# Hybrid decoder layer on eight cores: rotated keys transposed by DMA in place of TensorE and a VectorE copy

### What does this kernel compute?

```python
D_MODEL = 1024; BATCH = 8; SEQ = 2048; RET_HEADS = 4; RET_DK = 128; RET_DV = 256; CHUNK = 128
...
def retention_chunkwise(q, k, v):          # q, k: (B, S, H, dk) rotary applied; v: (B, S, H, dv)
    ...
    scores = jnp.einsum('bnihd,bnjhd->bnhij', q, k) * decay[None, None]
    inner = jnp.einsum('bnhij,bnjhe->bnihe', scores, v)
    kv = jnp.einsum('bnjhd,bnjhe,hj->nbhde', k, v, k_decay)       # state contribution: k^T v
    def step(state, kv_c):
        return chunk_decay * state + kv_c, state
    _, prev = lax.scan(step, init, kv)
    cross = jnp.einsum('bnihd,bnhde->bnihe', q, prev) * q_decay[None, None, :, :, None]
    return (inner + cross).reshape(B, S, H, dv)
...
def reference(...):                         # per layer
    x = x + 0.5 * swiglu(rmsnorm(x, ffn1_norm), ffn1_w1, ffn1_w3, ffn1_w2)
    h = rmsnorm(x, mix_norm)                # mixers: retention and RG-LRU on the same h
    ...
    x = x + merged @ w_out
    x = x + cross_attention(rmsnorm(x, xattn_norm), mem)
    x = x + 0.5 * swiglu(rmsnorm(x, ffn2_norm), ffn2_w1, ffn2_w3, ffn2_w2)
    return rmsnorm(x, final_norm)
```

### What does the change do?

The four TensorE transposes of a block and VectorE's copy out of PSUM go. In their place the SyncE queue issues two DMA transposes for a block, one for each head of the pair, from QK to KT. KT has two places, used by turns, and its four pieces are laid out by head and then by half, so the state product indexes them so. The transposes no longer take a PSUM bank. `MARGIN["pe"]` goes from 200 to 500 ns, so the whole program is scheduled anew.

```diff
-MARGIN = {"pe": 200.0}
+MARGIN = {"pe": 500.0}
...
-    KT = seq("KT", BF16, 512)
+    KT = seq("KT", BF16, 2 * 512)
...
             if d < 7:
-                b = bkm.next()
-                bv = banks[b][:, :].bitcast(BF16)
-                ks = [qt(2), qt(3)]
-
-                def fkt(e, bv=bv):
-                    ins = None
-                    for j in range(2):
-                        for h in range(2):
-                            ins = e.transpose(bv[:, (j * 2 + h) * 128:(j * 2 + h + 1) * 128],
-                                              ks[h].ap[:, o + j * 128:o + (j + 1) * 128], identb.ap)
-                    return ins
-                P.add("pe", fkt, reads=ks[0].hs + ks[1].hs + identb.hs, writes=[hbk[b]], cost=4 * 64)
-                kt = KT.v()
-                if KT_DVE:
-                    dve(lambda e, bv=bv: e.tensor_copy(kt.ap, bv[:, 0:512]), [hbk[b]], kt.hs, 512, 0.6)
-                else:
-                    act(kt.ap, bv[:, 0:512], AF.Copy, [hbk[b]], kt.hs, 512)
+                kt = KT.v((d % 2) * 512, 512)
+                for h in range(2):
+                    src = qt(2 + h)
+                    dst = KT.v((d % 2) * 512 + h * 256, 2, 128)
+                    P.add("sp", lambda e, src=src, dst=dst: e.dma_start_transpose(out=dst.ap, in_=src.ap[:, o:o + 256]),
+                          reads=src.hs, writes=dst.hs, cost=400, dma=128 * 256 * 2)
...
-                            ins = e.matmul(..., kt.ap[:, (j * 2 + h) * 128:(j * 2 + h + 1) * 128],
+                            ins = e.matmul(..., kt.ap[:, (h * 2 + j) * 128:(h * 2 + j + 1) * 128],
```

More of the change, by code:

```diff
@@ L1513, in fkv @@
                         for h in range(2):
-                            ins = e.matmul(banks[SBANK][:, h * 256:(h + 1) * 256], kt.ap[:, (j * 2 + h) * 128:(j * 2 + h + 1) * 128],
+                            ins = e.matmul(banks[SBANK][:, h * 256:(h + 1) * 256], kt.ap[:, (h * 2 + j) * 128:(h * 2 + j + 1) * 128],
                                            vss[j].ap[:, h * 256:(h + 1) * 256], start=(d == 0 and j == 0 and h == 0), stop=True,
```

### What does the profiler show before the change?

The page is one execution under the profiler, slowest core; times in us unless marked ns, Lnnn a source line. Parts: engine busy times, 40 slices in busy tenths (PEclk is TensorE's granted clock), DMA queues, the critical chain, the costliest instruction groups (busy, mean ns, idle before and its releaser), DMA issues.

```text
span 1706.0 us, 23838 instructions; the slowest of 8 cores (1702.1 to 1706.0 us)
## 1 busy us (share of the span) xinstructions
PE 1663.0 (97%) x8060; PEld 797.7 (47%) x8218; DVE 931.0 (55%) x1513; ACT 685.9 (40%) x1074; POOL 322.6 (19%) x341
## 2 busy tenths in 40 slices
PE   5999999999999999999999999999999999999997
PEld 3544445455444544444545444444444444444444
DVE  4678453223579776556676433668753222423456
ACT  4531111112247768676777733445330111011144
POOL 1111002011002554434335453100000000000000
PEclk9999999999999999999999999999999999999999
DMA  8944476155584322313201773752331222220022
GB/s 169 197 66 78 120 149 94 26 87 102 148 193 112 65 42 58 64 38 58 61 22 38 186 149 111 184 131 49 52 50 25 50 38 34 41 38 13 7 99 99
DMA packets 77621, 142.65 MB, mean 84 GB/s; under 512 B 22592, under 2 KB 45120, under 8 KB 72768
## 3 DMA queue, kind: packets, MB, share of 16 engines
q0 software_dynamic: 25344, 62.40, 24.3%
q1 hardware_dynamic: 52160, 78.73, 15.1%
HBM read 165.74 MB, written 33.55 MB: 117 GB/s over the span
## 4 chain that ended last, share of the span: by engine, by line
PE 91%; DVE 3%; DMA 2%; issue 2%; ACT 1%; POOL 0%; DVEq 0%; SPq 0%; ACTq 0%; POOLq 0%
PE bank L758 89%; DMA X<-x 1%; DMA W<-f_w 1%; DVE XC L1315 1%; PE bank L1482 0%; PE bank L1485 0%; DVE hT L995 0%; ACT MU L774 0%; DVE T L1393 0%; DVE T L1391 0%; DVE SG L1498 0%; PE bank L1514 0%; DVE SG L1406 0%; POOL ATP L1528 0%; DVE X L995 0%
## 5 line engine op out<-in xcount | busy, mean ns | idle before, releaser
L758 PE MATMUL bank<-hT,W 128*128 128x512 bf16 (+1 forms) x2857 | 615.9, 373 | 5.7 <-DVE hT L995 1.8
L758 PEld LDWEIGHTS bank<-hT,W 128*128 128x128 bf16 x2912 | 286.1, 98 | 324.9 <-issue 3.3
L774 ACT ACTIVATE STMP<-bank 128x512 f32<-128x512 f32 (+1 forms) x182 | 105.5, 582 | 538.7 <-PE bank L758 517.5
L758 PE MATMUL bank<-HID,W 128*128 128x512 bf16 (+1 forms) x1417 | 310.6, 373 | 2.6 <-DVE HID L1081 1.0
L1099 DVE SCALAR_TENSOR_TENSOR X<-bank,X 128x512 f32<-128x512 f32 (+1 forms) x264 | 176.7, 673 | 189.9 <-PE bank L758 189.4
L1081 DVE TENSOR_TENSOR HID<-bank,STMP 128x512 bf16<-128x512 f32 (+1 forms) x182 | 120.5, 671 | 247.9 <-PE bank L758 242.8
L758 PEld LDWEIGHTS bank<-HID,W 128*128 128x128 bf16 x1448 | 141.4, 98 | 161.4 <-issue 1.8
L788 POOL DMA_DIRECT2D W<-f_w x88 | 47.1, 547 | 739.2 <-PE bank L758 570.1
L774 ACT ACTIVATE SQN<-X 128x1024 bf16<-128x1024 f32 (+2 forms) x100 | 86.5, 883 | 132.6 <-DVE X L1099 57.2
L758 PE MATMUL bank<-hT,GW 128*128 128x512 bf16 x497 | 117.5, 379 | 2.9 <-DVE T L1393 2.1
L758 PE MATMUL bank<-hT,LW 128*128 128x512 bf16 x501 | 117.6, 379 | 0.9 <-DVE SG L1406 0.3
(11 more groups left out here) (161 smaller groups left out, 1755.9 us busy)
## 6 DMA issues: line engine op xcount, KB each, us to landing
W<-f_w POOLq DMA_DIRECT2D x44, 512.0 KB, 6.8
W<-f_w POOLq DMA_DIRECT2D x44, 256.0 KB, 9.3
park<-X SPq DMA_DIRECT2D x8, 1024.0 KB, 7.2
gate_scr<-GU SPq DMA_DIRECT2D x64, 128.0 KB, 1.9
GIN<-gate_scr SPq DMA_DIRECT2D x8, 1024.0 KB, 11.4
X<-park SPq DMA_DIRECT2D x8, 1024.0 KB, 14.5
X<-x SPq DMA_DIRECT2D x7, 1024.0 KB, 11.7
out<-X SPq DMA_DIRECT2D x12, 512.0 KB, 3.0
```

The costliest lines, as they stand in the source:

```text
L758: ins = e.matmul(out_ap, l, r, start=(start and i == 0), stop=(stop and i == n - 1), skip_group_check=skip)
L774: P.add("act", lambda e: e.activation(out, in_, func, **kw), reads=reads, writes=writes, cost=act_cost(n, nap), tab=tab)
```

### What were the times without the change?

| | |
|---|---|
| Time, median of 3 runs | 1708.27 us (1708.21 to 1708.96) |
| Profiled execution, its own time | 1707.91 us |
| Span in the profile (slowest core; all cores 1702.1 to 1706.0) | 1706.0 us |
| PE (TensorE) busy | 1663.0 us, 97% |
| DVE (VectorE) busy | 931.0 us, 55% |
| ACT (ScalarE) busy | 685.9 us, 40% |
| POOL (GpSimd) busy | 322.6 us, 19% |
| Share of the chain that ended last | PE 91%, DVE 3%, DMA 2%, issue 2%, ACT 1% |
| 530 to 760 us: PE, DVE busy; DMA share | 225.80, 156.33 us; 0.26 |
| 760 to 1000 us: PE, DVE busy; DMA share | 238.68, 147.03 us; 0.33 |
| VectorE's copies into KT | 14, 417 ns each |
| Granted clock of TensorE, each stretch | 1.00 |

### Faster or slower?

Change in run time: -0.15%.

The changed kernel takes 1705.79 us (median), the kernel before 1708.32 us, each run 19 times in alternation. The ratio is 0.9985, with a 95% interval of 0.9978 to 0.9991. So it is faster by 0.15%, 2.5 us.

A forecast was written before the change was run, and what follows sets the result against it. The prediction took TensorE to bound the kernel where the change acts. From 1708.3 us it took off 4 for the transposes, added 1 for DMA waits and took off 1 more: about 1704 us, range 1698 to 1711.

The forecast's parts named there:

- 1 us for TensorE waiting on transposed keys: At the state products: DMA transposes that queue behind weight and gate traffic cost 1 us of waits.
- The mis-sized step: In TensorE's queue: removing 14 groups of four transposes saves 3.1 us, at most 5.5 us; the sum took 4 us.
- its last 1 us: Last term of the sum 1708.3 - 4 + 1 - 1: 1 us taken off, no place in the kernel named.
- the higher margin: Whole program's new order, outside the start: wins back at most the 2.1 and 1.8 us waits; zero, plus or minus 3 us.
- the removed copies: On VectorE: 14 copies of 0.417 us go, 5.8 us in all, off the path, so the end gains nearly nothing.
- The strongest rival of the prediction: At the state products: slowed DMA transposes make 7 of 14 wait, 10 us, so about 1714 us; no separate chance given.
- about 3.7 us from issue to product: At the state products: the scheduler allows about 3.7 us from issue, so nearly all DMA transposes land in time.

The follow-up runs named there:

- run 19: Not a follow-up run: the words say each kernel was run 19 times in alternation, changed 1705.79 us, before 1708.32 us, ratio 0.9985.

### Why the kernel became faster by 2.5 us, and where the prediction was right or wrong

**The main cause.** TensorE is the engine that bounds this kernel, and 56 transposes left its queue. Each costs it 56 ns: when all of them were done three times over in the kernel before, with the order of every engine unchanged, twelve in a row took 0.67 us. The 112 more took 5.8 us of TensorE's time outside waits, 52 ns each, and made the kernel 5.5 us slower (3.4 to 7.5). So 56 of them are 2.9 to 3.1 us, and the time that TensorE spends outside waits fell by 3.2 us from before to after (mean of the eight cores). Putting 56 unused transposes back on TensorE, in the changed kernel's own order and with the keys still coming by DMA, took 2.95 us of TensorE's time, 53 ns each, and took the gain away: the ratio to the kernel before was 0.9998 (0.9989 to 1.0008), against 0.9985 for the changed kernel. So all the rest of the edit together, the new order with it, is worth nothing that can be told from zero (-1.9 to +1.4 us). The Trainium skill, in "TensorE: Matmul & The Clock Gate", section "Wait — 56ns, not 53.3ns?", states 55.6 ns from start to start for matmuls of 128 columns at full clock; the trace agrees, with 56 ns for these transposes.

**Why not the full 3.1 us.** The prediction had allowed 1 us for TensorE waiting on transposed keys behind other DMA traffic. The 1 us came, but not there. The changed kernel's trace names no wait on those keys: the DMA transposes landed after 2.5 us in the median, 5.5 us at worst on the slowest core and 6.9 us on any. The new order has small waits in other places, for instance 0.5 us on GpSimd's cast for the RG-LRU, and over the cores the waits outside the start went from 7.2 to 8.2 us. Idle time at the start was 19.5 and 19.9 us, less of a difference than from core to core. That gives -3.2 + 1.0 + 0.4 = -1.8 us for the mean span of the profiled executions; the measured times fell by 2.5 us, the ratio's interval being 1.5 to 3.8 us.

**The mis-sized step.** The prediction said 1704 us, 1698 to 1711, because TensorE bounds the mixers and work off its queue comes off the end; that mechanism held, and 1705.8 us is in the range. The sum took 4 us for the transposes, between 3.1 us (from the next product's start, 0.22 us for a group of four) and 5.5 us (from the drawn length). The first was the right one: 12 transposes, each drawn 219 ns long, started 56 ns apart, so the drawn length is mostly overlapped by the next matmuls. The sum was 1708.3 - 4 + 1 - 1, and its last 1 us has no source in the text, which took the higher margin as zero. With 3.1 in place of 4 and without that term it gives 1706.2 us, near the 1705.8 us measured; the prediction's own rows would have said so. This also bears on the chances. The largest, 0.55, stood on "faster by over 0.2%", and the measured gain was 0.15%, which was given 0.30: with 3.1 us less 1 us of waits, "within 0.2%" would have been the likeliest.

**VectorE.** The claim that the removed copies (5.8 us of VectorE's time) buy nothing was not tested by a run of its own. It agrees with the run in which 56 unused transposes were put back on TensorE: there VectorE still makes no copies, and the gain was gone all the same.

**The higher margin.** The prediction took it as zero, plus or minus 3 us. In the order that the changed kernel got, that fits, but by luck: as a statement on the edit it was too narrow, and nothing in the prediction told this order from the worse ones. The margin alone, with TensorE's transposes kept, made the kernel 0.84% slower (14 us), and the DMA transposes alone, at the old margin, made it 0.24% slower (4 us) instead of faster. At a margin between the two, the version with TensorE's transposes was 0.31% slower than before, the one with DMA transposes 0.35%. In all four, TensorE waited 4 to 9 us longer than before, in single waits of 1 to 5 us on operands that have little to do with the change: a tail weight that lands late, a result of ScalarE or VectorE. Keys that came late by DMA cost up to 1.0 us in one of them, 0.5 us in the mean of its cores.

**A second price** was paid in the dearest of these orders, that of the run with only the margin raised. After its 4.6 us wait the granted clock was 0.50, that is 1.2 instead of 2.4 GHz, and a group of eight matmuls took 3.57 us instead of 1.89. After the wait of 3.3 us the next 16 matmuls lost another 2.9 us. Over that run's cores the mean granted clock was 0.996 to 0.997, against 0.998 for the kernel before in the same session, which is about 3 us by an estimate from those clocks. A wait doesn't always cost this: at the margin of 350 ns and with TensorE's transposes, eight matmuls took 3.45 us after a wait of 2.37 us on one core, but 1.89 us after the same wait on another, where it was 2.61 us long; why they differ stays open. The Trainium skill, on the same page, section "What's actually happening", says that the clock of TensorE has a half rate besides the full one, and is gated by how busy the engine has been; the trace agrees, with 0.50 right after the 4.6 us wait and 1.00 before it and 8 us later.

**The strongest rival of the prediction** was that the DMA transposes, slowed by other traffic, would hold up half of the state products, for 1714 us. It did not happen in any of the three orders with DMA transposes: there was 1.0 us of such waits at most on any core, in the run at the old margin, and none that the profile shows in the changed kernel. The prediction read about 3.7 us from issue to product out of the scheduler's table, but in the order that came out 12 of the 14 products started about 7 us or more after their keys had landed. Only the first and the fifth were close, by 0.3 to 2.2 us on the eight cores, so there the escape was narrow. That the second place of the tile was needed for this was not tried.

**What stays open.** The runs show that, beside the 3 us of the transposes, a new order cost between nothing and 14 us, and through which waits. They don't show that the margin helps the DMA version by any mechanism. At 350 ns it was slower than at 500 by 0.5%, and no faster than at 200, with no waits for the keys named at 500 or 350, so the likeliest reading is that 500 ns happened on a good order for that version, as 200 ns did for the other. This rests on three margins for each version.

### What carries over to other kernels?

Where one engine is busy 97% of the span, count what leaves its queue by the distance from start to start, not by the drawn length. For a 128 x 128 transpose on TensorE that was 56 ns against 219 ns, so that moving 56 of them to the DMA queues is worth 3 us and no more.

Where a scheduler draws the order of the whole program, an edit to one operation changes every other place as well. Before such an edit is judged, hold the order and add or repeat the disputed work with its cost kept from the scheduler. Here two such runs gave 52 and 53 ns a transpose over the stretch that was touched, beside the 56 ns from the starts, while the edits with a free order scattered over 17 us. Compare the times within one session: of the three sessions here, the kernel before itself moved by 2 us from one to another, about as much as the gain.

On TensorE, look for single waits of several us first, and count the slow matmuls behind them too. A wait's label names one operand; look whether another landed just before the start.

### What did the runs show of the hardware that was not expected?

A DMA transpose of a quarter of the data is hardly cheaper. The cross-attention's transposes (128 x 1024 elements of 2 bytes) hold the SyncE queue for 1232 ns and land after 3.1 us; those of the keys (128 x 256) hold it for 1183 ns and land after 2.5 us (medians). By these two sizes a small one costs mostly a fixed time, so that one transpose for both heads may be the better cut; this was not tried.

GpSimd's busy time rose from 322.6 to 336.6 us with the same 341 instructions; the additions that write the rotated tile went from 1393 to 1550 ns on average, through a few long ones (2302 ns at most before, 3287 ns after), as their median stayed at 1272 ns. No loss from it shows, as GpSimd is busy for 20% of the span. The DMA transposes need not be the reason: with the margin alone raised, and no DMA transpose of keys in the kernel, it was 332.2 us and the additions took 1579 ns. What slows these instructions wasn't isolated.
